# Foreign scan of a hybrid encoder block: other slots for the scalings and the high and low halves of the next segment's tokens

### Which function is being tuned?

```python
h = _rmsnorm(x, norm1_w[l])          # x * rsqrt(mean(x * x) + RMS_EPS) * w
p = h @ w_in[l]
...
def step(state, inp):                # one per token, forwards and backwards
    r_t, w_t, k_t, v_t, kk_t, a_t = inp
    sa = jnp.einsum('bhvk,bhk->bhv', state, kk_t)
    state = (state * w_t[:, :, None, :]
             - sa[..., None] * (kk_t * a_t)[:, :, None, :]
             + v_t[..., None] * k_t[:, :, None, :])
    y_t = jnp.einsum('bhvk,bhk->bhv', state, r_t)
    return state, y_t
```

### What was edited?

Three tuples of slots change. Entry `k` of `SCALE_AT` is the slot of the scaling of tile `k`; entry `q` of `HIGH_AT` and `LOW_AT` is the slot of the halves of tiles `2q` and `2q + 1`. They hold for the segments from the third on; the second has tuples of its own in `places`, and the first is done ahead of the slots. What is computed, and on which engine, stays.

```diff
-        SCALE_AT, HIGH_AT, LOW_AT, SUM_AT = (0, 0, 1, 2, 2, 2, 7, 9), (3, 4, 7, 10), (4, 6, 9, 11), (1, 4)
+        SCALE_AT, HIGH_AT, LOW_AT, SUM_AT = (0, 1, 3, 4, 6, 6, 8, 8), (3, 6, 7, 9), (5, 8, 9, 10), (1, 4)
```

### What did one profiled run look like?

The page is one execution under the profiler, slowest core; times in us unless marked ns, Lnnn a source line. Parts: engine busy times, 40 slices in busy tenths (PEclk is TensorE's granted clock), DMA queues, the critical chain, the costliest instruction groups (busy, mean ns, idle before and its releaser), DMA issues. The chain is left out here.

```text
span 901.3 us, 33161 instructions; the slowest of 8 cores (891.7 to 901.3 us)
## 1 busy us (share of the span) xinstructions
PE 804.1 (89%) x14784; PEld 639.9 (71%) x14784; DVE 627.8 (70%) x1042; ACT 560.2 (62%) x1045; POOL 40.6 (5%) x108
## 2 busy tenths in 40 slices
PE   3768999989999999899997949999878699999996
PEld 2556777878778778778786748878665377777774
DVE  4686788888787878978868666674635666666654
ACT  3695687778877877778777525544326554444442
POOL 1032002002001020000000000000000000000000
PEclk9988899999999999999999959999889999999999
DMA  8721121111101101000002213300206185555521
GB/s 237 226 66 48 29 57 27 49 39 49 38 27 50 38 15 38 15 3 15 3 15 84 72 39 118 98 27 3 96 3 249 60 324 200 188 201 205 210 95 47
DMA packets 23660, 76.70 MB, mean 85 GB/s; under 512 B 3392, under 2 KB 3904, under 8 KB 20704
## 3 DMA queue, kind: packets, MB, share of 16 engines
q1 hardware_dynamic: 23520, 74.60, 24.9%
HBM read 73.54 MB, written 1.05 MB: 83 GB/s over the span
## 5 line engine op out<-in xcount | busy, mean ns | idle before, releaser
L1074 PE MATMUL far_proj<-all_hT,far_w_hi 128*128 128x258 f16 x1216 | 217.6, 280 | 8.5 <-DVE all_hT L804 8.4
L1074 PE MATMUL far_proj<-all_hT,far_w_lo 128*128 128x258 f16 x608 | 169.2, 278 | 0.0
L471 ACT ACTIVATE far_GV<-far_pg 128x512 f16<-128x512 f32 x154 | 84.5, 599 | 82.4 <-PE far_pg L133 82.4
L1074 PEld LDWEIGHTS far_proj<-all_hT,far_w_hi 128*128 128x128 f16 x1216 | 110.7, 100 | 31.4 <-issue 10.4
L1074 PEld LDWEIGHTS far_proj<-all_hT,far_w_lo 128*128 128x128 f16 x608 | 59.9, 98 | 10.1
L963 DVE TENSOR_TENSOR far_X<-far_pg,scan_maskL 128x512 f16<-128x512 f32 x70 | 48.0, 686 | 27.2 <-PE far_pg L133 26.7
L1440 ACT ACTIVATE own_GV<-own_pg 128x512 f16<-128x512 f32 x44 | 24.1, 595 | 47.6 <-PE own_pg L133 47.6
L2302 ACT ACTIVATE ffn_sig<-ffn_g 128x256 f32<-128x256 f32 x22 | 8.4, 384 | 72.7 <-PE ffn_u L2366 72.7
L133 PEld LDWEIGHTS far_pg<-far_GV,far_Nh 64*64 64x64 f16 x1344 | 34.4, 109 | 20.3 <-issue 16.3
L133 PE MATMUL far_pg<-far_GV,far_Nh 64*64 64x64 f16 x1344 | 43.5, 196 | 2.7 <-ACT far_GV L471 2.0
L133 PE MATMUL far_pg<-far_X,far_GV 64*64 64x64 f16 x1120 | 31.4, 196 | 9.3 <-DVE far_X L963 9.2
(11 more groups left out here) (358 smaller groups left out, 2310.2 us busy)
## 6 DMA issues: line engine op xcount, KB each, us to landing
all_arrays<-w_in SPq DMA_DIRECT2D x23, 512.0 KB, 5.5
all_ffn_st_gu<-w_gu SPq DMA_DIRECT2D x8, 1024.0 KB, 6.1
all_arrays<-xT SPq DMA_DIRECT2D x28, 256.0 KB, 3.5
all_arrays<-w_gu SPq DMA_DIRECT2D x7, 1024.0 KB, 6.1
ffn_st_gu<-w_gu SPq DMA_DIRECT2D x7, 1024.0 KB, 6.1
all_arrays<-x SPq DMA_DIRECT2D x24, 256.0 KB, 3.7
all_ffn_st_d<-w_down SPq DMA_DIRECT2D x8, 512.0 KB, 6.3
all_arrays<-w_down SPq DMA_DIRECT2D x7, 512.0 KB, 6.4
```

The costliest lines, as they stand in the source:

```text
L471: nc.scalar.activation(dst, src, ACT.Copy, scale=scale).then_inc(sem, 1)
L1074: ins = nc.tensor.matmul(proj[n % 2][:, 0:SEGW], w[:, place, k, :], hT[s % 2][:, h, k, :], start=(k == 0 and t == 0), stop=(k == KT - 1 an ...
```

### How fast was the old version?

| what | value |
|---|---|
| time, median of 3 runs | 903.19 us |
| profiled execution, its own time | 903.14 us |
| span of its slowest core (core 0) | 901.3 us |
| spans of all eight cores | 891.7 to 901.3 us |
| TensorE matmul busy (PE) | 804.1 us, 89% |
| TensorE weight load busy (PEld) | 639.9 us, 71% |
| VectorE busy (DVE) | 627.8 us, 70% |
| ScalarE busy (ACT) | 560.2 us, 62% |
| GpSimd busy (POOL) | 40.6 us, 5% |

### What happened to the run time?

New time over old: 0.989, so faster.

The change makes the kernel faster by 1.1%: the ratio of the times is 0.989 (95% interval 0.9846 to 0.9934), which at the 903.53 us of the kernel before (four runs) is 9.9 us less, with an interval of 6.0 to 13.9 us. The median is 894.61 us, the profiled execution 895.74 us. The forecast was 899.5 us, a gain of 4 us: right in its sign, less than half of the size. Ratios and single times in this text leave out the executions in which some cores were granted a lower clock, and medians count them; so ratios are compared here, and medians are not.

A forecast was written before the change was run, and what follows sets the result against it. The prediction took TensorE to bound the foreign scan, with only its waits for far_X able to change. Saving 5.3 us less 1.5 us of new waits gave about -4 us: 899.5 us, range 894 to 905 us.

The forecast's parts named there:

- What bounds the scan: Foreign scan, 200 to 300 us: TensorE sets the time, busy 96.36 of 100 us, VectorE 81.36; only TensorE's idle time can change.
- The three scalings ahead of slot 3: Slot 2's three scalings (1.27 us) delay far_X; moving them returns 0.9 us in each of some six segments, 5.3 us.
- New small waits, 1.5 us: Slots 5 and 10 get a 0.69 us subtraction each, slot 6 one scaling more: 1.5 us lost over the scan.
- Slot 8's new work: Slot 8 takes two scalings and a half, about 1.5 us, where VectorE idles 1.50 us ahead of far_X: nearly free.
- that slot 2 was the only place that gives anything: The only saving counted was far_X's wait behind slot 2's three scalings, 5.3 us over some six segments.
- Slower, about 906 us: far_X or the run's state late by 0.7 us in two slots per segment: 8 us lost against 5 saved.

### Why was the prediction only half right?

**The main cause of the outcome.** VectorE works in program order, and the scalings of the next segment's tokens stood in its two fullest places, two in slot 0 and three in slot 2, ahead of far_X, the product for which TensorE waits at each doubling level. A segment of 256 tokens is scanned in twelve slots, one for each doubling level, and it is measured here on TensorE, from its first matmul on far_X in one slot 11 to the one in the next, as the mean of eight cores; where nothing else is said, it is the last segment that has scalings beside it. It took 60.65 us before and takes 58.43 after. With the pieces of the first six of the eight tiles of x moved alone (five scalings, two low halves and one high half) it took 58.52 us, so these bring 2.13 of the 2.22 us, and 7.3 us of the kernel's time. With three scalings put back together into slot 2 of the changed kernel a segment took 59.19 us, 0.76 more, and the kernel kept 5.2 us of its gain of 9.9 (the ratios' intervals, 0.9915 to 0.997 and 0.9846 to 0.9934, overlap, so here the segments decide). With two scalings in slot 0 again, and the one of slot 3 in slot 1, it took 59.02 us, 0.59 more. In the mean of the last four segments these two are 0.78 and 0.27 us, of 1.57.

**What bounds the scan: right.** TensorE had been busy for 96.36 of 100 us and is now for 97.43, with no engine's work changed.

**The three scalings ahead of slot 3: right, and nearly in size.** The prediction gave 0.9 us for each of six segments, 5.3 us. The stretch from slot 2 to slot 3 fell from 5.64 to 4.47 us, and by 1.02 us in the mean of four; but only five segments have these slots within the scan, since the third segment's first slots lie ahead of it. That is 5 x 1.02 = 5.1 us.

**New small waits, 1.5 us: right in the net size, in part by luck.** In the mean of four the stretch from slot 3 to 4 takes 0.40 us longer, 4 to 5 is 0.46 shorter, 5 to 7 0.04 shorter, and 7 to 11 0.32 longer (19.48 against 19.16): +0.22 us, over five segments 1.1 us. Two waits are new: 0.40 us in slot 4, behind the scaling that came to slot 3, and 0.27 us in slot 11, behind the low half that came to slot 10. The prediction had allowed for such. It had not counted the wait of 0.38 us that slot 5 loses, since a low half left slot 4; that one pays for the first of the new ones. Slot 8's new work did fall into idle time, as the prediction said: no wait for VectorE came up behind it.

**The step that failed: that slot 2 was the only place that gives anything.** The sum had no term for slots 0 and 1, although the change takes one of two scalings out of slot 0. The stretch from slot 11 to slot 2 fell from 15.19 to 14.09 us in the last segment, by 0.77 in the mean of four and by 0.37 in the first of the five: 3.5 us in all. In the segment behind them, which has no scalings, another 1.0 us went. With these the sum is -5.1 + 1.1 - 3.5 - 1.0 = -8.5 us, near the measured 9.9 (6.0 to 13.9) and the 8.0 us by which the mean of the eight cores' spans fell. Of the 1.10 us between slots 11 and 2 in the last segment, 0.74 came with the first six tiles alone (14.45 us), so they are mostly VectorE's, and in the changed kernel two scalings back in slot 0 took 0.75 us away again (0.51 of the 0.77 in the mean of four). The other 0.36 came with the pieces of the last two tiles, which gave 0.34 back between slots 7 and 11.

**Why this part was easy to miss.** The prediction read TensorE's idle time, and there was little of it in slot 2, where VectorE is still late by the work of slots 0 and 1. The kernel before, core 0, slot 2 of the last segment that has scalings beside it (the other four have no such wait for VectorE there):

```profile
374.01 1.15 PE L1189 MATMUL far_ring<-all_ident,far_bk 64*64 64x64 f32 x32
375.52 0.44 PE L133 MATMUL far_pg<-far_X,far_GV 64*64 64x64 f16 x16 [0.36 <-DVE far_X L963]
```

The same place with the pieces of the first six tiles moved alone, core 0:

```profile
364.28 0.97 PE L1189 MATMUL far_ring<-all_ident,far_bk 64*64 64x64 f32 x26
365.04 0.22 PE L133 MATMUL far_pg<-far_X,far_GV 64*64 64x64 f16 x2
365.09 0.23 PE L1189 MATMUL far_ring<-all_ident,far_bk 64*64 64x64 f32 x2
365.10 0.23 PE L133 MATMUL far_pg<-far_X,far_GV 64*64 64x64 f16 x4
```

Counted from the start of the transposes (L1189), far_X is taken 1.51 us later before and 0.76 us later there: a gain of 0.75 us, of which only 0.36 stood in the trace as idle time. The rest is overlap: with far_X at hand, its first matmuls start among the last of the transposes. It is a gain of the whole chain: the matmul behind them (L1074) starts 2.13 us after the transposes before, at 376.14, and 1.39 us after them there, at 365.67.

**ScalarE's waits: not in the prediction, and worth little.** TensorE also idled for ScalarE in slot 0, 0.83 us per segment for far_Xs and 0.22 for far_GV, two operands that ScalarE copies for it, and after the change 0.25 and none, since one high half (0.62 us) left ScalarE's unbroken row of work there. That looks like half of the gain, and it is not: with the pieces of the last two tiles moved alone these waits fall in the same way and the ratio is 0.9998 (0.9982 to 1.0014). TensorE then meets VectorE's lateness one slot on, and again in slot 11. With the rest of the change in place these pieces are worth 0.09 us of a segment, and about 1.2 us once in the segment behind the last scaled one, where VectorE has no scalings (60.37 against 59.15 us from slot 11 to slot 11).

**Slower, about 906 us: did not happen.** VectorE's lateness at the new places cost 0.40 us in slot 4 and 0.34 from slot 7 to 11, against the 0.7 us in each of two slots that this case assumed, and slot 5 lost a wait of 0.38 us.

What stays open: why the mean of the four segments falls by 1.57 us and the last by 2.22. A part of it is that the wait in slot 2 stood in the last one alone. In the first two of the four TensorE also idles for 0.3 to 1.8 us around slot 0 with no releaser in the trace, in all the kernels, and no run here was made on that. Open too is what the high half that went from slot 4 to 6 is worth, as it never moved alone.

With the three scalings put back into slot 2 of the changed kernel, far_X starts as they end, though its own operand had been there for 2.3 us: core 0 has the scalings from 316.86, far_X at 318.05 with no idle time between, and the matmul that wrote its operand ended at 315.74. The Trainium skill (PSUM — Partial Sum Buffer, Engine vs sequencer instructions) says that the queues of ScalarE, VectorE and GpSimd are strictly first in, first out. The trace agrees.

### What carries over to other kernels?

When background work is slotted beside a chain that several engines pass between them, count it on the in-order engine slot by slot, and look at every slot whose load changes, not only at the one with the largest wait. Judge a shortened wait by the distance between like instructions of the bound engine over a whole period: here a wait for ScalarE that halved was worth nothing, as VectorE was behind one slot later. And spread the crowds of the later engine first. Here a repair of the second engine was worth nothing ahead of that, and behind it 0.09 us of a segment.

### What did the runs show of the hardware?

A late operand can cost TensorE more than the idle time beside it shows. In the scan's 64x64 tiles the first matmuls of far_X started among the last transposes when far_X was there (groups of 0.22 to 0.26 us, starts 0.01 to 0.05 us apart), and behind them, after 0.36 us idle, when it was not: 0.75 us for 0.36 shown. The Trainium skill (TensorEngine Tiling (Array Packing), Key Properties) says that different tiles can load weights and multiply in parallel, and these interleaved rows agree.

The two table loads that ScalarE has in a segment of the scan took 1.28 us each, in the last slot and in slot 0. After the change, core 6:

```profile
299.66 0.58 ACT L471 ACTIVATE far_GV<-far_pg 128x512 f16<-128x512 f32 x1
300.26 1.28 ACT L561 ACT_TABLE_LOAD   x1
301.55 1.06 ACT L561 ACTIVATE all_arrays<-all_arrays 128x1024 f32<-128x1024 f32 x1
302.51 0.37 ACT L471 ACTIVATE far_Xs<-far_pq 128x256 f32<-128x256 f32 x1
```

The function starts 0.01 us behind the load. The Trainium skill (ScalarE: Activation LUTs, What ACT_TABLE_LOAD costs) has about 1283 ns for the load, which is the 1283 ns of every load of these two lines here, and adds a drain of about 1380 ns. Here no such time is seen on either side of the load: the copy before ends at 300.24 (299.66 + 0.58), the load starts at 300.26. Where they differ, the measurement decides.
